# Running sums on VectorE in place of triangular products in a hybrid decoder step

## The chip, the cores and the metric

One Trainium2 chip, eight cores. All eight run the same program on their own share of the work; no core talks to another. The metric is the device time of the slowest core in microseconds, the median of three runs.

## The reference

One layer of a hybrid decoder: 256 prompt tokens and 8 samples of 8 new tokens, width 2048, float32. What the change touches are the sums of log decays over tokens. Cut to that:

```
h = rmsnorm(x) @ w_in          # q, k, v and gates of both branches
log_a = log_sigmoid(ga1 @ w_gla_a2 + b_gla_a) / 16     # per token, 4 heads x 128 features
lf    = log_sigmoid(ff + b_fox_f)                      # per token, 8 heads

# gated linear attention (GLA), chunk-wise, exact:
b = cumsum(log_a over tokens)
q_dec, k_inv, k_end = q*exp(b), k*exp(-b), k*exp(b_last - b)
o = q_dec @ S + causal(q_dec @ k_inv.T) @ v
S = S*exp(b_last) + k_end.T @ v

# forgetting attention (FoX): logit[t,s] = q_t.k_s/sqrt(d) + c_t - c_s
c = cumsum(lf over tokens)     # the samples also have 256 cached keys, values and lf by page
```

Then both branches are projected and merged, an output projection, a residual, a SwiGLU feed-forward of width 5632, and norms.

## The kernel before

Each core does 40 tokens to the end: 32 of the prompt's and the 8 of one sample. It computes keys and decays for all 256 prompt tokens (and its 8), since its 32 tokens look back on them. All activations stay in SBUF; the weights, some 256 MB, stream through a ring.

The ring is `weights_raw`: sixteen slots (`RAW`) of 512 KB, filled two at a time by the SyncE queue with 1 MB transfers (`load`, L400). A transfer is issued when both of its slots' former units are done (`units_done`). A unit is what TensorE does with one slot. `PLAN`, an order written out by hand, lists the units: keys of the first two heads (units 0 to 3), blocks of 512 output columns in 4 or 8 units each (4 to 21), keys (22, 23) and so on; later GLA values (`gv`), FoX values (`fv`), gates, the projections, the feed-forward. A key unit is eight products of 128 weights by 264 tokens, a block unit four of 40 tokens by 256 columns, on two halves of the array at once.

Every engine walks the same list of units in its own program order. Small work is hung between the units by constants (`AT_...`): TensorE does it after the unit of that number, ScalarE and VectorE have their part at that number plus one or more, and each waits for the others by semaphores. So an instruction that waits holds back everything behind it on its engine.

Around the change, in that order: after unit 3 the rows of the narrow projection are joined; VectorE forms `lf_rows`, 8 heads by 264 tokens, at 4. After unit 5 (`AT_ZA`) TensorE forms the input of the decay gate token by token, 128 tokens by 512 features; ScalarE (Abs, Exp, Ln: `softplus_minus`) and VectorE (`log_sigmoid`) make `la` of it, and `la_ready` is raised. After unit 13 (`AT_SUMS`) TensorE multiplies `la` by triangular matrices of ones out of the table `rules`: per head and feature the sum from each key to the start of the core's own 32 tokens (`R_M`), the sum to the end of the prompt for half a head (`R_END`), the samples' sums (`R_M_S`, `R_END_S`); `lf_rows` is transposed as well. ScalarE takes the exponentials out of PSUM at 14 (`decays_ready`): `k_dec`, `decay_q`, `k_end`, `k_end_s`. From unit 17 on (`AT_TOK`) TensorE transposes `x_in`, four tiles at a time in eight groups; ScalarE and VectorE copy the groups out in turn into `x_tok` through two banks, so the third group waits for the copy of the first. After unit 19 (`AT_FOX_SUMS`) TensorE forms the FoX sums, again by triangular matrices, of `lf_tok` and of the cached values `lf_past`; VectorE copies them to `fox_rows` and builds `c_rows` at 20. At `AT_QK` (34) the keys' decays are multiplied in.

The table `rules` is 128 partitions by 2376 columns of float32. ScalarE's queue issues it among the first transfers, and the residual's tokens (`resid`) behind it. TensorE needs it first after unit 3.

Of the kernel before, what the change touches and what calls it, by code (L numbers as in the profile page):

```python
# [14 lines left out]
P = 128  # L15
# [154 lines left out]
AT_SUMS = AT_ZA + 8  # L170
AT_FOX_SUMS = AT_SUMS + 6
AT_TOK = AT_SUMS + 4
# [8 lines left out]
R_M = 0  # L181
R_END = R_M + 2 * SEQ
R_LATER = R_END + 2 * SEQ
R_MASK = R_LATER + 2 * SEQ
R_KEEP = R_MASK + SEQ
R_MASK_S = R_KEEP + 2 * OWN
R_M_S = R_MASK_S + NT
R_END_S = R_M_S + NT
R_KEEP_S = R_END_S + NT
R_SEL = R_KEEP_S + NT  # L190
R_IDENT = R_SEL + 2 * P
# [15 lines left out]
narrow_ready lf_exp_ready lf_ready za_done la_exp_ready la_ready sums_done decays_ready  # L207
fox_sums_done fox_rows_ready key_read x_turned x_tok_act x_tok_dve
# [13 lines left out]
def hybrid_step(nc, xT, x_tokens, page_rows, row_in_page, cache_kT, cache_v, cache_lf, state_gla, g_final, gains_in, rules_in, a2_in, w_narrow,  # L222
# [27 lines left out]
    with ExitStack() as ctx:  # L250
# [39 lines left out]
        e_la = tok_flat[:, 8 * T:8 * T + 3 * GH * DK].rearrange("p (a b) -> p a b", a=3)  # L290
        early = flat(k_dec)
# [47 lines left out]
        lf_tok = sb("lf_tok", [P, 3, FH])  # L339
# [136 lines left out]
        def _(act):  # L476
# [17 lines left out]
            def decays(u):  # L494
                if u == AT_SUM + 1:
                    act.wait_ge(on["x_mean_ready"], 1)
                    rough_rstd(rstd_x[:, :], mean_x, "x_rstd_rough")
                if u == AT_JOIN + 1:
                    act.wait_ge(on["narrow_ready"], 1)
                    softplus_minus(e_f, z_f).then_inc(on["lf_exp_ready"], 1)  # L500
                if u == AT_ZA + 1:

                    act.wait_ge(on["za_done"], 1)
                    softplus_minus(e_la[:, 0:2, :], psum[:, 5:7, :])
                    softplus_minus(e_la[0:NT, 2, :], bank(7, 0, 512, NT)).then_inc(on["la_exp_ready"], 1)
                if u == AT_SUMS + 1:
                    act.wait_ge(on["sums_done"], 1)
                    of_prompt = psum[:, 5:7, :].rearrange("p b (h t) -> p (b h) t", h=2)
                    of_samples = bank3(MORE, SEQ, GH, 2 * NT)
                    of_sample, to_end_s = of_samples[:, :, 0:NT], of_samples[:, :, NT:2 * NT]  # L510
                    act.activation(k_dec[:, :, NT:T], of_prompt, ACT.Exp, scale=1.0 / 16)
                    act.activation(k_dec[:, :, 0:NT], of_sample, ACT.Exp, scale=1.0 / 16)
                    act.activation(decay_q[:, :, NT:MINE], of_prompt[:, :, 0:OWN], ACT.Exp, scale=-1.0 / 16)
                    act.activation(decay_q[:, :, 0:NT], of_sample, ACT.Exp, scale=-1.0 / 16)
                    act.activation(k_end[:, :], bank(MORE, 0, SEQ, ZDK), ACT.Exp, scale=1.0 / 16)
                    act.activation(k_end_s[:, :, :], to_end_s, ACT.Exp, scale=1.0 / 16)
                    at = SEQ + 2 * GH * NT
                    act.activation(lf_tok[:, 0:2, :], bank3(MORE, at, 2, FH), ACT.Copy)
                    act.activation(lf_tok[0:NT, 2, :], bank(MORE, at + 2 * FH, FH, NT), ACT.Copy).then_inc(on["decays_ready"], 1)
# [152 lines left out]
        def _(dve):  # L672
# [19 lines left out]

            def decays(u):
# [18 lines left out]
                if u == AT_JOIN + 1:  # L712
                    dve.wait_ge(on["lf_exp_ready"], 1)
                    log_sigmoid(lf_rows[:, :], z_f, e_f).then_inc(on["lf_ready"], 1)
                if u == AT_ZA + 2:
                    dve.wait_ge(on["la_exp_ready"], 1)
                    log_sigmoid(la[:, 0:2, :], psum[:, 5:7, :], e_la[:, 0:2, :])
                    log_sigmoid(la[0:NT, 2, :], bank(7, 0, 512, NT), e_la[0:NT, 2, :]).then_inc(on["la_ready"], 1)
                if u == AT_FOX_SUMS + 1:

                    dve.wait_ge(on["fox_sums_done"], 1)
                    dve.wait_ge(on["bias_rows_set"], 1)
                    dve.wait_ge(on["rules_landed"], 16)
                    dve.tensor_copy(fox_rows[0:FH, 0:2 * SEQ], bank(MORE, 0, 2 * SEQ, FH))
                    dve.tensor_copy(fox_rows[0:FH, 2 * SEQ:], bank(VALUES, 0, NT, FH))
                    dve.tensor_scalar(c_own[:, NT:MINE], bank(MORE, 0, OWN, FH), -1.0, None, ALU.mult)
                    link(dve.tensor_scalar(c_own[:, 0:NT], bank(VALUES, 0, NT, FH), -1.0, None, ALU.mult))
                    for g in range(GROUPS):
                        select = rule(R_SEL + P * g, P, FH).rearrange("p (j r) -> p j r", j=4)
                        for n, at in enumerate((NT, 0)):  # L730
                            dve.tensor_copy(c_rows[0:FH, g, n, :], rule(R_SEL + P * g, P, FH))
# [222 lines left out]
        def _(pe):  # L954
# [99 lines left out]
            def decays(u):  # L1054
# [27 lines left out]
                if u == AT_ZA:  # L1082

                    pe.wait_ge(on["narrow_ready"], 1)
                    pe.wait_ge(on["tok_rstd_ready"], 2)
                    pe.wait_ge(on["a2_landed"], 16)
                    for s in range(2):
                        add(bank(5 + s), ga1[:, NT + P * s:NT + P * s + P], a2, start=True, stop=True)
                    add(bank(7, 0, 512, NT), ga1[:, 0:NT], a2, start=True, stop=True).then_inc(on["za_done"], 1)
                if u == AT_SUMS:  # L1090

                    pe.wait_ge(on["la_ready"], 1)
                    pe.wait_ge(on["lf_ready"], 1)
                    for h in range(GH):
                        of_head = slice(DK * h, DK * h + DK)
                        for s in range(2):
                            add(bank(5 + h // 2, (h % 2) * SEQ, SEQ), la[:, s, of_head], rule(R_M + SEQ * s, SEQ), start=s == 0, stop=s == 1)
                    for s in range(2):
                        add(bank(MORE, 0, SEQ, ZDK), la[:, s, 0:ZDK], rule(R_END + SEQ * s, SEQ), start=s == 0, stop=s == 1)
                    for h in range(GH):  # L1100
                        of_head = slice(DK * h, DK * h + DK)
                        add(bank(MORE, SEQ + 2 * NT * h, 2 * NT), la[0:NT, 2, of_head], rule(R_M_S, 2 * NT, NT), start=True, stop=True)
                    at = SEQ + 2 * GH * NT
                    for s in range(2):
                        turn(bank(MORE, at + FH * s, FH), lf_rows[:, NT + P * s:NT + P * s + P], FH)
                    turn(bank(MORE, at + 2 * FH, FH, NT), lf_rows[:, 0:NT], FH).then_inc(on["sums_done"], 1)
                if u == AT_FOX_SUMS:
                    pe.wait_ge(on["decays_ready"], 1)
                    pe.wait_ge(on["lf_past_landed"], 16 * PAGES)
                    pe.wait_ge(on["key_read"], 2)  # L1110
                    for s in range(2):
                        add(bank(MORE, 0, SEQ, FH), lf_tok[:, s, :], rule(R_M + SEQ * s, SEQ), start=s == 0, stop=s == 1)
                    for s in range(2):
                        add(bank(MORE, SEQ, SEQ, FH), lf_past[:, s, :], rule(R_LATER + SEQ * s, SEQ), start=s == 0, stop=s == 1)
                    add(bank(VALUES, 0, NT, FH), lf_tok[0:NT, 2, :], rule(R_M_S, NT, NT), start=True, stop=True).then_inc(on["fox_sums_done"], 1)
# [204 lines left out]
def _rules(core):  # L1320

    start = OWN * core
    position = np.concatenate([np.arange(start, start + OWN), np.arange(0, start), np.arange(start + OWN, SEQ)])
    later, key = position[:, None], position[None, :]
    before = (key < later) & (later < start)
    within = (key >= start) & (key < start + OWN) & (later >= start) & (later <= key)
    sums = before.astype(np.float32) - within.astype(np.float32)
    to_end = (later > key).astype(np.float32)
    place = np.arange(SEQ)
    past = (place[:, None] > place[None, :]).astype(np.float32)  # L1330
# [8 lines left out]

    halves(R_M, sums)  # L1340
    halves(R_END, to_end)
    halves(R_LATER, past)
# [4 lines left out]
    out[0:NT, R_M_S:R_M_S + NT] = -(n[:, None] <= n[None, :]).astype(np.float32)  # L1347
    out[0:NT, R_END_S:R_END_S + NT] = n[:, None] > n[None, :]
    out[0:NT, R_KEEP_S:R_KEEP_S + NT] = n[:, None] <= n[None, :]
    for h in range(FH):  # L1350
        out[h, R_SEL + 32 * h:R_SEL + 32 * h + 32] = 1.0
# [7 lines left out]
def _lay_out(inputs):  # L1359
# [11 lines left out]
        "cache_kT": a["cache_k"][0].transpose(0, 3, 2, 1).reshape(POOL * DH, FH * PAGE),  # L1371
        "cache_v": a["cache_v"][0].reshape(POOL * PAGE, FH * DH),
        "g_final": _by_halves(np.broadcast_to(a["g_final"], (MINE, D))),
        "cache_lf": a["cache_lf"][0].reshape(POOL * PAGE, FH),
# [37 lines left out]
    for core in range(CORES):  # L1412
# [5 lines left out]
        if core % 2:  # L1418
# [4 lines left out]
            "page_rows": np.repeat(a["page_table"][core:core + 1], P, axis=0),  # L1423
# [51 lines left out]
```

## Time and profile before

| | us |
|---|---|
| median of 3 runs (lowest to highest) | 815.24 (813.35 to 839.37) |
| the profiled execution, device time | 812.32 |
| its span, core 5, the longest (cores 803.7 to 810.5) | 810.5 |
| TensorE busy | 622.2 |
| VectorE busy | 85.0 |
| ScalarE busy | 60.5 |
| moved by DMA | 265.10 MB, mean 327 GB/s |

The times of single instructions below come from the profiled execution; its device time is 1.8 us over the span. Busy times of engines overlap.

### The profile page before, as it was taken

To read this page: it belongs to the slowest core of one execution; us is meant where nothing else is said; L and a number is where in the kernel's file an instruction comes from. 1 tells how busy PE (TensorE), PEld (TensorE's weight loads), DVE (VectorE), ACT (ScalarE), POOL (GpSimd) and SP (SyncE) were. 2 spreads that over 40 slices of the span, in tenths; PEclk is the share of its full clock that TensorE was granted. 3 is DMA by queue.
4 is the path that set the end of the run, shared out by engine and by line. 5 is a ranking of instruction groups with operands and counts; after the bars stand their busy time and mean duration, and the time that the engine had idled before them with its cause. 6 is when DMAs were issued, how large, how long until landed. Compare 5 with 4: busy or idle time off the path is not lost.

```text
span 810.5 us, 10787 instructions; the slowest of 8 cores (803.7 to 810.5 us)
## 1 busy us (share of the span) xinstructions
PE 622.2 (77%) x4969; PEld 347.2 (43%) x4969; DVE 85.0 (10%) x187; ACT 60.5 (7%) x145; POOL 15.3 (2%) x29
## 2 busy tenths in 40 slices
PE   2999999999999999866666666666576666666665
PEld 1756664667676655433323332323232223323222
DVE  4112122121221300100000000000000000000002
ACT  4031010010100101000100000000000000000001
POOL 2200000000000000000000000000000000000000
PEclk7899999999999999999999999999999999999998
DMA  8999988999999989999999999999999999999993
GB/s 255 338 339 343 332 286 280 302 336 333 340 347 334 337 290 324 346 340 344 335 341 344 340 332 347 339 342 342 335 340 346 344 336 336 343 342 338 338 343 135
DMA packets 37883, 265.10 MB, mean 327 GB/s; under 512 B 4558, under 2 KB 4558, under 8 KB 6479
## 3 DMA queue, kind: packets, MB, share of 16 engines
q1 hardware_dynamic: 35973, 258.51, 94.0%
q0 software_dynamic: 1344, 4.01, 1.5%
q10 hardware_dynamic: 522, 1.91, 0.7%
q8 instruction: 39, 0.64, 0.3%
q14 instruction: 5, 0.04, 0.0%
HBM read 263.06 MB, written 1.34 MB: 326 GB/s over the span
## 4 chain that ended last, share of the span: by engine, by line
DMA 55%; PE 43%; SPq 0%; issue 0%; DVE 0%; ACT 0%; DVEq 0%
PE banks L956 42%; DMA weights_raw<-in_w_gate_up 31%; DMA weights_raw<-in_w_down 17%; DMA weights_raw<-in_w_out 5%; DMA weights_raw<-in_w_key 2%; PE banks L959 1%; SPq L404 0%; ACT y L645 0%; DVE y L753 0%; SPq L405 0%; ACT y L637 0%; DVE resid L908 0%; ACT rms L492 0%; ACT rms L491 0%; DVE rms L916 0%
## 5 line engine op out<-in xcount | busy, mean ns | idle before, releaser
L956 PE MATMUL banks<-weights_raw,area 128*40 128x256 f32 x2368 | 291.0, 389 | 163.1 <-DMA weights_raw<-in_w_gate_up 102.7
L956 PEld LDWEIGHTS banks<-weights_raw,area 128*40 128x40 f32 x2368 | 135.7, 118 | 313.8 <-DMA weights_raw<-in_w_gate_up 143.8
L956 PE MATMUL banks<-weights_raw,x_in 128*40 128x256 f32 (+2 forms) x1024 | 130.5, 425 | 0.9 <-DVE y L753 0.9
L956 PE MATMUL banks<-x_in,weights_raw 128*128 128x264 f32 x384 | 93.4, 403 | 13.9 <-DMA weights_raw<-in_w_key 13.9
L956 PEld LDWEIGHTS banks<-x_in,weights_raw 128*128 128x128 f32 x384 | 75.2, 199 | 30.7 <-DMA weights_raw<-in_w_key 14.4
L956 PEld LDWEIGHTS banks<-weights_raw,x_in 128*40 128x40 f32 (+2 forms) x1024 | 55.6, 115 | 43.6 <-issue 11.0
L858 DVE SCALAR_TENSOR_TENSOR y<-banks,rms,y 104x256 f32<-104x256 f32 x11 | 5.3, 483 | 376.2 <-PE banks L956 376.2
L956 PE MATMUL banks<-weights_raw,y 128*32 128x128 f32 (+2 forms) x416 | 30.0, 317 | 0.0
L956 PEld LDWEIGHTS banks<-weights_raw,y 128*32 128x32 f32 (+1 forms) x416 | 16.5, 112 | 19.4 <-issue 15.4
L614 ACT ACTIVATE y<-banks,rms 104x256 f32<-104x256 f32 x11 | 5.2, 476 | 202.2 <-PE banks L956 202.2
L956 PE MATMUL banks<-weights_raw,fox_in 128*40 128x256 f32 x128 | 14.8, 381 | 2.3 <-DMA weights_raw<-in_w_pb 2.3
L628 ACT ACTIVATE area<-banks 128x160 f32<-128x160 f32 x11 | 3.3, 304 | 172.3 <-PE banks L959 172.3
L956 PE MATMUL banks<-weights_raw,gla_in 128*40 128x256 f32 x128 | 16.0, 384 | 0.0
L956 PE MATMUL banks<-probs_t,x_tok 128*128 128x256 f32 x64 | 16.0, 392 | 0.0
L865 DVE RECIPROCAL gates<-exps 104x256 f32<-104x256 f32 x8 | 14.0, 1753 | 0.3
L956 PEld LDWEIGHTS banks<-probs_t,x_tok 128*128 128x128 f32 x64 | 11.5, 189 | 4.5 <-issue 3.2
L956 PE MATMUL banks<-mix,x_tok 128*128 128x192 f32 x64 | 12.5, 339 | 0.0
L956 PEld LDWEIGHTS banks<-mix,x_tok 128*128 128x128 f32 x64 | 10.2, 189 | 3.2 <-issue 3.2
L956 PEld LDWEIGHTS banks<-weights_raw,fox_in 128*40 128x40 f32 x128 | 7.6, 117 | 8.4 <-DMA weights_raw<-in_w_pb 3.1
L956 PEld LDWEIGHTS banks<-weights_raw,gla_in 128*40 128x40 f32 x128 | 7.0, 116 | 6.9 <-issue 2.9
L600 ACT ACTIVATE exps<-banks,rstd_tok 104x256 f32<-104x256 f32 x8 | 3.8, 475 | 76.2 <-PE banks L956 76.2
L753 DVE COPY y<-banks 128x384 f32<-128x384 f32 (+1 forms) x8 | 5.0, 625 | 34.6 <-PE banks L956 34.6
(220 smaller groups left out, 214.0 us busy)
## 6 DMA issues: line engine op xcount, KB each, us to landing
weights_raw<-in_w_gate_up SPq DMA_DIRECT2D x88, 1024.0 KB, 22.8
weights_raw<-in_w_down SPq DMA_DIRECT2D x44, 1024.0 KB, 22.8
weights_raw<-in_w_gates SPq DMA_DIRECT2D x32, 1024.0 KB, 12.9
weights_raw<-in_w_fox SPq DMA_DIRECT2D x24, 1024.0 KB, 15.3
weights_raw<-in_w_gla SPq DMA_DIRECT2D x16, 1024.0 KB, 9.7
weights_raw<-in_w_out SPq DMA_DIRECT2D x16, 1024.0 KB, 22.5
weights_raw<-in_w_pa SPq DMA_DIRECT2D x8, 1024.0 KB, 11.2
weights_raw<-in_w_pb SPq DMA_DIRECT2D x8, 1024.0 KB, 12.7
```

Source lines behind the costliest of these rows:

```text
L600: act.activation(exps[0:PAIR, j % 2, :], result, ACT.Exp, scale=rstd_tok[0:PAIR, 5:6]).then_inc(on["block_copied"], 1)
L614: act.activation(silu_g[:, 0, :], result, ACT.Silu, scale=rms[:, 0, 1:2]).then_inc(on["block_copied"], 1)
L628: act.activation(hidden[b % 2][:, :, :], turned(), ACT.Copy).then_inc(on["turned_copied"], 1)
L753: dve.tensor_copy(y[:, 2 * b:2 * b + 2, 0:width], bank3(5 + b % 2, 0, 2, width)).then_inc(on["y_ready_dve"], 1)
L858: dve.scalar_tensor_tensor(out=hidden_tok[:, b % 2, :], in0=result, scalar=rms[:, 0, 1:2], in1=silu_g[:, 0, :], op0=ALU.mult, op1=ALU.mult ...
L865: dve.reciprocal(gates[:, j - J_GATE_A, :], e).then_inc(on["gate_ready"], 1)
L956: return pe.matmul(out, lhsT, rhs, start=start, stop=stop, skip_group_check=True)
L959: return pe.transpose(out, in_, ident[0:rows, 0:rows])
```

## The change

The sums over tokens are made by VectorE with scans along the free axis, one feature per partition, so no triangles are needed. Four things follow.

The decay gate's input is computed feature by feature, with tokens as columns (`la_of`): four products of 256 columns and four of 8 in place of three of 512. The prompt's tokens are laid out in another order on each core: its own 32, then those before it backwards, then those after it backwards, so that each sum is a scan. The cached pages are laid out backwards too, on the host.

For each of four heads a scan of 224 elements and one of 40 fill `k_dec` with sums; four short instructions derive `k_end` and `k_end_s`. ScalarE's exponentials then run from SBUF, all of `k_dec` in one instruction, at the new `AT_EXPS` (14). The FoX sums are three scans of `lf_rows` at 4 and, for the cached values, one scan of 255 elements out of PSUM after two small transposes.

The places move: `AT_FOX_SUMS` from 19 to 11, `AT_TOK` from 17 to 13; `AT_SUMS` is gone. The token transposes wait for `la_ready` and no more for `decays_ready`. `rules` shrinks from 2376 to 1089 columns.

```diff
-AT_SUMS = AT_ZA + 8
-AT_FOX_SUMS = AT_SUMS + 6
-AT_TOK = AT_SUMS + 4
+AT_FOX_SUMS = AT_ZA + 6
+AT_TOK = AT_ZA + 8
+AT_EXPS = AT_ZA + 9
...
-                    softplus_minus(e_la[0:NT, 2, :], bank(7, 0, 512, NT)).then_inc(on["la_exp_ready"], 1)
-                if u == AT_SUMS + 1:
-                    act.wait_ge(on["sums_done"], 1)
...
-                    act.activation(k_dec[:, :, NT:T], of_prompt, ACT.Exp, scale=1.0 / 16)
-                    act.activation(k_dec[:, :, 0:NT], of_sample, ACT.Exp, scale=1.0 / 16)
...
+                    softplus_minus(e_la_s, bank3(7, 0, GH, NT)).then_inc(on["la_exp_ready"], 1)
+                if u == AT_EXPS:
+                    act.wait_ge(on["scans_ready"], 1)
+                    link(act.activation(decay_q[:, :, :], k_dec[:, :, 0:MINE], ACT.Exp, scale=-1.0 / 16))
+                    act.activation(k_end[:, :], k_end[:, :], ACT.Exp, scale=1.0 / 16)
+                    act.activation(k_end_s[:, :, :], k_end_s[:, :, :], ACT.Exp, scale=1.0 / 16)
+                    act.activation(flat(k_dec), flat(k_dec), ACT.Exp, scale=1.0 / 16).then_inc(on["decays_ready"], 1)
...
+            def minus_sums(out, steps_on, x):
+                return dve.tensor_tensor_scan(out, steps_on, x, 0.0, ALU.mult, ALU.subtract)
+            def sums_to_start(out, x, chain):
+                return dve.tensor_tensor_scan(out, x, chain, 0.0, ALU.add, ALU.mult)
...
                     log_sigmoid(lf_rows[:, :], z_f, e_f).then_inc(on["lf_ready"], 1)
+                    dve.wait_ge(on["lf_ready"], 1)
+                    dve.wait_ge(on["bias_rows_set"], 1)
+                    dve.wait_ge(on["rules_landed"], 16)
+                    minus_sums(fox_rows[0:FH, 0:OWN], ones[0:FH, 0:OWN], lf_rows[:, NT:MINE])
+                    minus_sums(fox_rows[0:FH, 2 * SEQ:], ones[0:FH, 0:NT], lf_rows[:, 0:NT])
+                    sums_to_start(fox_rows[0:FH, OWN:SEQ], lf_rows[:, MINE - 1:T - 1], rule(R_CHAIN, SEQ - OWN, FH))
                 if u == AT_ZA + 2:
                     dve.wait_ge(on["la_exp_ready"], 1)
-                    log_sigmoid(la[:, 0:2, :], psum[:, 5:7, :], e_la[:, 0:2, :])
-                    log_sigmoid(la[0:NT, 2, :], bank(7, 0, 512, NT), e_la[0:NT, 2, :]).then_inc(on["la_ready"], 1)
+                    for n in range(2):
+                        log_sigmoid(la_of[:, 2 * n:2 * n + 2, NT:T], bank3(5 + n, 0, 2, SEQ), e_la[:, n, :]...)
+                    log_sigmoid(la_of[:, :, 0:NT], bank3(7, 0, GH, NT), e_la_s).then_inc(on["la_ready"], 1)
+                    dve.wait_ge(on["la_ready"], 1)
+                    for h in range(GH):
+                        sums_to_start(k_dec[:, h, MINE:T], la_of[:, h, MINE - 1:T - 1], rule(R_CHAIN, SEQ - OWN))
+                        scanned = minus_sums(k_dec[:, h, 0:MINE], rule(R_STEP, MINE), la_of[:, h, 0:MINE])
+                    link(scanned)
...
+                                             op0=ALU.mult, op1=ALU.add)
+                    dve.tensor_tensor(k_end_s[:, :, :], k_dec[:, :, 0:NT], ..., ALU.subtract).then_inc(on["scans_ready"], 1)
                 if u == AT_FOX_SUMS + 1:
-                    dve.wait_ge(on["fox_sums_done"], 1)
...
+                    dve.wait_ge(on["lf_past_turned"], 1)
+                    dve.tensor_tensor_scan(fox_rows[0:FH, SEQ + 1:2 * SEQ], bank(MORE, 0, SEQ - 1, FH), ones[0:FH, 0:SEQ - 1], 0.0, ALU.add, ALU.mult)
...
-                    for s in range(2):
-                        add(bank(5 + s), ga1[:, NT + P * s:NT + P * s + P], a2, start=True, stop=True)
-                    add(bank(7, 0, 512, NT), ga1[:, 0:NT], a2, start=True, stop=True).then_inc(on["za_done"], 1)
-                if u == AT_SUMS:
...
+                    for h in range(GH):
+                        add(bank(5 + h // 2, (h % 2) * SEQ, SEQ), a2[:, DK * h:DK * h + DK], ga1[:, NT:T], start=True, stop=True)
+                    for h in range(GH):
+                        last = add(bank(7, NT * h, NT), a2[:, DK * h:DK * h + DK], ga1[:, 0:NT], start=True, stop=True)
+                    last.then_inc(on["za_done"], 1)
                 if u == AT_FOX_SUMS:
-                    pe.wait_ge(on["decays_ready"], 1)
+                    pe.wait_ge(on["la_ready"], 1)
                     pe.wait_ge(on["lf_past_landed"], 16 * PAGES)
...
+                    for s in range(2):
+                        last = turn(bank(MORE, P * s, P, FH), lf_past[:, s, :])
+                    last.then_inc(on["lf_past_turned"], 1)
...
                     if u == AT_TOK + b:
-                        pe.wait_ge(on["decays_ready"], 1)
+                        pe.wait_ge(on["la_ready"], 1)
```

## Rows read from the trace of the kernel before

**Rows 1.** The cores: span and mean granted TensorE clock.
```profile
core 5: 810.5 us, clock 0.975
```

**Rows 2.** Chain that ended last, core 5: start us, us, what.
```profile
4.08 15.36 DMA weights_raw<-in_w_key
...
19.48 40.43 PE banks L956 x237
...
331.20 19.99 DMA weights_raw<-in_w_out
```

**Rows 3.** Stretches of core 5: busy by engine, then clock, DMA share, GB/s.
```profile
100.00:120.00 20.00, 20.00 (x143) 13.83 (x143) 3.87 (x10) 2.83 (x7) 0.00 (x0) 1.00 0.89 292
120.00:140.00 20.00, 20.00 (x184) 9.11 (x183) 3.49 (x8) 1.76 (x4) 0.00 (x0) 1.00 0.83 274
140.00:160.00 20.00, 20.00 (x185) 12.74 (x185) 4.16 (x7) 1.85 (x5) 0.60 (x1) 1.00 0.91 299
...
280.00:300.00 20.00, 19.13 (x167) 11.71 (x167) 2.74 (x5) 1.39 (x3) 0.00 (x0) 1.00 0.86 297
...
340.00:800.00 460.00, 297.03 (x2412) 139.54 (x2410) 11.65 (x30) 15.13 (x40) 0.00 (x0) 0.99 0.99 338
```

**Rows 4.** Weight transfers issued at 48.5 and 116.5 us: count, KB, us to landing.
```profile
weights_raw<-in_w_key SPq DMA_DIRECT2D x1, 1024.0 KB, 16.5
...
weights_raw<-in_w_fox SPq DMA_DIRECT2D x1, 1024.0 KB, 5.2
```

**Rows 5.** TensorE of core 5 in order of time: start us, us, what.
```profile
42.61 2.93 PE L956 MATMUL banks<-k_dec 17*128 17x512 f32 x6
...
45.47 8.79 PE L956 MATMUL banks<-weights_raw,x_in 128*40 128x256 f32 x64
...
54.19 5.72 PE L956 MATMUL banks<-rules,la 128*128 128x256 f32 x28
...
59.99 0.40 PE L959 MATMUL banks<-rules,tok 104*128 104x104 f32 x2
...
63.90 0.66 PE L959 MATMUL banks<-rules,x_in 128*128 128x128 f32 x4
...
67.06 1.03 PE L956 MATMUL banks<-rules,lf_tok 128*8 128x256 f32 x4
...
...
69.01 0.66 PE L959 MATMUL banks<-rules,x_in 128*128 128x128 f32 x4
...
72.84 3.75 PE L956 MATMUL banks<-x_in,weights_raw 128*128 128x264 f32 x16
```

**Rows 6.** ScalarE and VectorE of core 5 in order of time.
```profile
34.88 0.43 DVE L684 SCALAR_TENSOR_TENSOR rstd_x<-y,rstd_x 128x264 f32<-128x264 f32 x1
...
45.57 1.02 ACT L486 ACTIVATE x_tok<-banks 128x1024 f32<-128x1024 f32 x1 [2.30 <-PE banks L956]
...
48.68 0.57 ACT L486 ACTIVATE x_tok<-banks 8x512 f32<-8x512 f32 x1
...
50.60 1.81 DVE L691 SCALAR_TENSOR_TENSOR la<-banks,x_tok 128x1024 f32<-128x1024 f32 x2 [6.41 <-ACT x_tok L488]
...
61.01 0.19 ACT L512 ACTIVATE k_dec<-banks 128x32 f32<-128x32 f32 x1
...
64.59 0.69 ACT L527 ACTIVATE x_tok<-banks,rstd_tok 128x512 f32<-128x512 f32 x1 [2.72 <-PE banks L959]
```

**Rows 7.** The costliest groups, VectorE's reciprocal: busy us, mean ns.
```profile
L865 DVE RECIPROCAL gates<-exps 104x256 f32<-104x256 f32 x8 | 14.0, 1753 | 0.3
```

**Rows 8.** DMA queues of core 5 from 15 to 19.4 us: packets, MB, share.
```profile
q10 hardware_dynamic: 87, 0.83, 49.2%
q1 hardware_dynamic: 95, 0.67, 48.8%
```

**Rows 9.** Stretch of core 5; the granted clock is the third figure from the end.
```profile
45.50:54.00 8.50, 8.50 (x65) 4.48 (x64) 1.81 (x2) 5.26 (x7) 0.00 (x0) 0.80 0.98 343
```

**Rows 10.** TensorE of core 3 in order of time.
```profile
43.67 7.11 PE L956 MATMUL banks<-weights_raw,x_in 128*40 128x256 f32 x64
```

More of the change, by code:

```diff
@@ L178 @@
 AT_FOX = [end + 3 for end in FV_END]
[L181 to L184, printed above, removed]
+R_MASK = 0
 R_KEEP = R_MASK + SEQ
 R_MASK_S = R_KEEP + 2 * OWN
[L187 to L191, printed above, removed]
+R_KEEP_S = R_MASK_S + NT
+R_CHAIN = R_KEEP_S + NT
+R_STEP = R_CHAIN + SEQ - OWN
+R_NOT_AFTER = R_STEP + MINE
+R_LAST = R_NOT_AFTER + SEQ
+R_IDENT = R_LAST + 1
 R_PAIR = R_IDENT + P
@@ L206 @@
 x_mean_ready x_rstd_rough rstd_ready narrow_done narrow_scaled join_done tok_rstd_done tok_rstd_ready
-narrow_ready lf_exp_ready lf_ready za_done la_exp_ready la_ready sums_done decays_ready
-fox_sums_done fox_rows_ready key_read x_turned x_tok_act x_tok_dve
+narrow_ready lf_exp_ready lf_ready za_done la_exp_ready la_ready scans_ready decays_ready
+lf_past_turned fox_rows_ready key_read x_turned x_tok_act x_tok_dve
 gla_qk_ready gla_attn_done mix_attn_ready mix_kend_ready y_done y_ready_act y_ready_dve
@@ new lines, in decays @@
+                    log_sigmoid(la_of[:, :, 0:NT], bank3(7, 0, GH, NT), e_la_s).then_inc(on["la_ready"], 1)
[4 more added lines that the diff above has]
+                    link(scanned)
+                    behind = gla_stat[0:ZDK, 0, 0:1]
@@ new lines, in decays @@
+                    link(dve.tensor_tensor(behind, k_dec[0:ZDK, 0, T - 1:T], la_of[0:ZDK, 0, T - 1:T], ALU.add))
+                    link(dve.scalar_tensor_tensor(out=behind, in0=behind, scalar=rule(R_LAST, 1, ZDK), in1=k_dec[0:ZDK, 0, MINE - 1:MINE],
+                                                  op0=ALU.mult, op1=ALU.subtract))
+                    dve.scalar_tensor_tensor(out=k_end[:, :], in0=rule(R_NOT_AFTER, SEQ, ZDK), scalar=behind, in1=k_dec[0:ZDK, 0, NT:T],
+                                             op0=ALU.mult, op1=ALU.add)
@@ new lines, in decays @@
+                    dve.tensor_tensor(k_end_s[:, :, :], k_dec[:, :, 0:NT], k_dec[:, :, NT - 1:NT].to_broadcast([P, GH, NT]), ALU.subtract
+                                      ).then_inc(on["scans_ready"], 1)
+                if u == AT_FOX_SUMS + 1:
+                    dve.wait_ge(on["lf_past_turned"], 1)
+                    dve.wait_ge(on["ones_ready"], 1)
+                    dve.tensor_tensor_scan(fox_rows[0:FH, SEQ + 1:2 * SEQ], bank(MORE, 0, SEQ - 1, FH), ones[0:FH, 0:SEQ - 1], 0.0, ALU.add, ALU.mult)
+                    dve.tensor_scalar(c_own[:, NT:MINE], fox_rows[0:FH, 0:OWN], -1.0, None, ALU.mult)
+                    link(dve.tensor_scalar(c_own[:, 0:NT], fox_rows[0:FH, 2 * SEQ:], -1.0, None, ALU.mult))
@@ L1086, in decays @@
                     pe.wait_ge(on["a2_landed"], 16)
-                    for s in range(2):
-                        add(bank(5 + s), ga1[:, NT + P * s:NT + P * s + P], a2, start=True, stop=True)
-                    add(bank(7, 0, 512, NT), ga1[:, 0:NT], a2, start=True, stop=True).then_inc(on["za_done"], 1)
-                if u == AT_SUMS:
[L1092 to L1095, printed above, removed]
-                        for s in range(2):
[L1097 to L1106, printed above, removed]
@@ L1107, in decays @@
-                if u == AT_FOX_SUMS:
-                    pe.wait_ge(on["decays_ready"], 1)
[L1109 to L1115, printed above, removed]
+                    for h in range(GH):
+                        add(bank(5 + h // 2, (h % 2) * SEQ, SEQ), a2[:, DK * h:DK * h + DK], ga1[:, NT:T], start=True, stop=True)
@@ L1322, in _rules @@
     start = OWN * core
[L1323 to L1330, printed above, removed]
+    position = np.concatenate([np.arange(start, start + OWN), np.arange(start - 1, -1, -1), np.arange(SEQ - 1, start + OWN - 1, -1)])
     queries = position[0:OWN]
@@ L1338, in halves @@
             out[:, at + s * m.shape[1]:at + (s + 1) * m.shape[1]] = m[P * s:P * s + P]
-    halves(R_M, sums)
-    halves(R_END, to_end)
-    halves(R_LATER, past)
     halves(R_KEEP, keep.astype(np.float32))
@@ L1346, in _rules @@
         out[32 * j:32 * j + NT, R_MASK_S:R_MASK_S + NT] = np.where(n[None, :] <= n[:, None], 0.0, NEVER)
-    out[0:NT, R_M_S:R_M_S + NT] = -(n[:, None] <= n[None, :]).astype(np.float32)
-    out[0:NT, R_END_S:R_END_S + NT] = n[:, None] > n[None, :]
     out[0:NT, R_KEEP_S:R_KEEP_S + NT] = n[:, None] <= n[None, :]
-    for h in range(FH):
-        out[h, R_SEL + 32 * h:R_SEL + 32 * h + 32] = 1.0
+    others = position[OWN:]
+    out[:, R_CHAIN:R_CHAIN + SEQ - OWN] = (others != start - 1) & (others != SEQ - 1)
+    out[:, R_STEP:R_STEP + MINE] = np.arange(MINE) != NT
+    out[:, R_NOT_AFTER:R_NOT_AFTER + SEQ] = position < start + OWN
+    out[:, R_LAST] = position[-1] >= start + OWN
     out[:, R_IDENT:R_IDENT + P] = np.eye(P)
@@ L1422, in _lay_out @@
             "xT": x.reshape(T, KT, P).transpose(2, 1, 0),
-            "page_rows": np.repeat(a["page_table"][core:core + 1], P, axis=0),
+            "page_rows": np.repeat(a["page_table"][core:core + 1, ::-1], P, axis=0),
             "state_gla": state.transpose(1, 0, 2),
```

32 lines of the change are left out of this document (10 added, 22 removed).

## The prediction

> **What bounds the kernel now.** I read the cores first: all eight run the same program, the profiled core is the longest at 810.5 us, and the execution took 812.3 us, so 1.8 us lie around the span [rows 1]. Second, the chain that ended last [rows 2]. The reader is to see two regimes. Until 19.4 us the chain waits for the first key weights; from there to about 331 us it runs on TensorE alone; from 331 us each link is a weight transfer. Third, the DMA share slice by slice [rows 3]. From 340 us to 800 us the DMA engines are busy 0.99 of the time at 338 GB/s, and so they are in nearly all of the slices before, but between 100 and 160 us they fall to 292, 274 and 299 GB/s, and between 280 and 300 us to 297. Against some 340 GB/s this is (48 + 66 + 41)/340 x 20 = 9.1 us and 43/340 x 20 = 2.5 us of transfer time that nobody used. So the end is the time for 265 MB at full rate plus the holes, and TensorE makes the holes: the sixteen weight slots are handed back when TensorE has finished a unit. Fourth, therefore, the time from issue to landing [rows 4]: a transfer issued at 48.5 us sits in a queue and lands 16.5 us later; one issued at 116.5 us lands after 5.2 us, because nothing is ahead of it. In the holes TensorE is late, and every microsecond it is earlier is a microsecond earlier for everything after, as long as there are holes left. The change acts at 41 to 72 us, ahead of both holes.
>
> **TensorE's part, removed and added.** The products with the triangles start at 54.19 us, and the next work (the turn of the first block) at 59.99 us: 5.80 us go, the turns of the log forget values among them [rows 5]. The attention's sums go from 67.06 us to the next transposes at 69.01 us: 1.95 us go. Together 7.75 us. What comes in is two transposes of an 8-column tile; four transposes take 0.66 us, 0.15 each, so 0.3 us. The gate input product changes shape: three products of 512 columns in 2.93 us become four of 256 columns and four of 8. By columns that is 4 x 256 against 3 x 512, two thirds or 1.9 us; but the removed group shows that products of a few columns cost what their weight load costs, near 0.2 us each, 0.9 for four. I take no difference (bounds: 0.9 us gained, 0.5 lost). The token transposes are moved up by four units, not added to. Net on TensorE: 7.75 - 0.3 = 7.45, with the gate input's bounds some 7.4 to 8.3; I take 7.6. All of it lies on the path: in that stretch TensorE is busy throughout.
>
> **The new waits.** TensorE now waits for the log decays (the signal la_ready) after unit 11, two units earlier than it did; queued behind are all later weight units. On core 5 ScalarE's three passes over the prompt run from 45.57 to 48.7 us as before; the samples' three passes shrink from 8x512 at 0.57 us and more to 128x32 at 0.19 us, so they end at about 49.4 us and not 50.6; VectorE's pair, 1.81 us before, becomes some 1.4, so la_ready comes at about 50.8 us [rows 6]. TensorE gets there at 45.47 + 6/8 x 8.79 = 52.1 us: no wait. On a core whose clock isn't low in that stretch (core 3, 7.11 us for the eight [rows 10]) it would be there at 50.8: none either.
>
> The second wait is longer in the making. The third group of token transposes needs ScalarE's copy of the first; that copy is queued behind ScalarE's four exponentials; these wait for VectorE's scans. No row shows a scan. The nearest is a two-operand VectorE instruction, 0.43 us for 264 elements [rows 6]; the dearest per element is the reciprocal, 1.753 us for 256 or 6.8 ns each [rows 7]. A scan must have its last result before the next, so I take twice the two-operand rate: 2.1 ns per element, the eight scans (4 x 264 elements) 2.2 us plus 0.07 each to start, 2.8 us, done at 53.6. Four short instructions, two of them linked: 1.0, 54.6. Exponentials: 160 columns with a link 0.35, then 0.3 and 0.1, then 1056 columns at the 1.02 us of 1024: 56.4. The copy, 0.69: 57.1. TensorE is there at 52.1 + 0.3 + two units 1.8 + the block's turn 0.3 + twice (0.6 + 0.9) = 57.5 us. No wait on core 5; on a core that isn't slowed by the low clock TensorE is there 1.3 us too early. I charge 0.3 us. At the plain two-operand rate it is nought, at the reciprocal's rate the scans take 7.8 us in place of 2.8, the copy comes at 62.1, TensorE waits 4.6 us, and VectorE's scan of the cached sums (255 elements, 1.7 us) with the row instructions behind it makes the next copy 1.3 us late as well: 5.9 us.
> The Trainium skill, "DVE: opcode table, instruction layouts, handler registers and perf-mode slots", section 6 (Datapath and trigger behaviour), says that the built-in scan loses a bubble to every element and runs at half throughput. No row here shows it. It speaks against replacing parallel products by scans, but by it the sum would be the one above, no other.
>
> The other moves are covered. The attention's own three scans sit on VectorE at unit 4, ahead of the second key's copy; about 1 us; TensorE doesn't ask for that copy until unit 22. The wait for the turned cache values on VectorE at unit 12 holds back only the copies already counted. The pool queue's instructions are the same. Faster TensorE could run into weights that haven't landed: it starts the first key unit of this stretch (unit 22) at 72.8 us [rows 5], its weights land at 48.5 + 16.5 = 65.0 us [rows 4], and it will want them at 72.8 - 7.6 + 1.8 = 67.0 (1.8 for three transposes that stood behind it), so 2 us are left, and 3.9 with the smaller table.
>
> **The smaller table.** 2376 columns become 1089, 9504 bytes a partition become 4356: 0.66 MB less, 1.95 us at 338 GB/s. As bytes these are worth nothing while there are holes. But the table travels beside the first key weights, for which everything waits until 19.4 us: from 15 to 19.4 us the table's queue moved 0.83 MB and the weights' 0.67 MB [rows 8]. In descriptors (one partition's share of a transfer) that is 87 of 9504 bytes against 82 of 8192: the queues take turns by descriptor. With 4356 bytes, 82 turns carry 82 x 12548 = 1.03 MB, 3.0 us at 341 GB/s in place of 4.4: 1.4 us. If the turns went by bytes, the residual behind the table would fill the gap and the gain were nought; the most is 1.95. I take 1.4.
>
> **The sum.** 7.6 + 1.4 - 0.3 = 8.7 us off 812.3 gives 803.6 for the profiled execution. The median shown is 2.9 us above that execution; the same 8.7 off 815.24 gives 806.5. It can't be much more: holes of 9.1 + 2.5 and 1.95 us of bytes cap the gain at 13.6 us, and the holes must be left for the shift to pass through, 11.6 against 8.7, which they are. One uncertainty goes both ways: on core 5 a piece of the units ahead of the triangles runs at the low one of the clock's two levels (granted 0.80 in the mean; 1.2 GHz for a part, 2.4 for the rest) and eight units take 8.79 us, on core 3 they take 7.11 [rows 9, 10]. Such a piece may go or come on any core: plus or minus 1.7.
>
> **The rivals.**
> (a) The transfers hide it. For it: 327 GB/s mean, share 0.99 or 1.00 outside four slices; if HBM, not the empty queue, made the holes, an earlier TensorE only lengthens the queue. Against: 5.2 us to landing inside the hole. Then 0 to 2 us are won: 814.3. Chance 0.10.
> (b) VectorE's scans run at the reciprocal's rate: TensorE waits 5.9 us, 9.0 - 5.9 = 3.1 won: 812.1. For it: each scan is serial. Against: only that one operation of VectorE is so dear. Chance 0.12.
> (c) More than forecast: the low stretches go, and TensorE is never kept waiting: 9.0 + 0.5 + 1.7 = 11.2, at most 13.6: 802 to 804. Chance 0.09.
> (d) Slower. The chain scans, exponentials, copy, transposes becomes the bound at TensorE's third token group. It decides from the point where its waits pass 9.0 us in sum, which by the working above is at some 9 ns an element (1056 elements ahead of the first copy, 255 ahead of the second); at 20 ns the waits are 18.5 and 4.7 us and the kernel loses about 14 us: 829. For it: nothing in the rows but that no scan is there. Chance 0.03.
> The forecast, 804 to 809, has 0.66.
>
> **How the numbers follow.** A measurement of this kernel can tell about 2%, 16 us, from no change. The cap of 13.6 us lies under that, so faster by over 2% needs something not in the rows: 0.03. Slower by over 2% is the far part of (d) or something unseen: 0.03. Within 2%: 0.94. The range goes from 802.5, which takes in most of (c), to 812.5, which takes in (b) and leaves (a) and (d) out.
>
> **What would show it.** The first key unit starting near 18 us on core 5, and some 1.4 us earlier on the others. No products with the rules as moving operand between the units of 45 to 70 us but the two small transposes. GB/s between 100 and 160 us still short of 340, by some 2 us in sum rather than 9; the hole before 300 us still there, some 9 us sooner. A scan of 224 elements near 0.6 us. The first transfer link of the chain at 322 us rather than 331. I am wrong if TensorE shows an idle time of over a microsecond at the transposes, if the hole at 100 to 160 us closes without the end coming sooner, or if the rate after 340 us differs.

## The result and the profile after

| | before | after |
|---|---|---|
| median of the runs, us | 814.33 (4 runs) | 805.43 (4 runs) |
| ratio, undisturbed runs | | 0.9895, 95% interval 0.9872 to 0.9917 |
| profiled execution, us | 812.32 | 805.38 |
| its longest span, us | 810.5 (core 5) | 803.4 (core 5) |
| mean span of the eight cores, us | 806.9 | 800.8 |

(One more run of the kernel before came with the result, so its median is 814.33 and not 815.24.) In each series some executions had one die or both slowed by a few per cent; the ratios leave them out, and of e2, whose profile had cores 0 and 1 slowed, the means below are of the other six cores. A later series had the changed kernel again, at 0.9911 (0.9887 to 0.9936). The gain is 1.0% in the mean of the two, some 8 us, where 8.7 were forecast.

The chain that ended last, core 5 (start us, us, what), to be held against [rows 2]:

```profile
3.29 13.88 DMA weights_raw<-in_w_key
17.22 32.71 PE banks L973 x203
...
321.85 19.40 DMA weights_raw<-in_w_out
```

The same two regimes, the second one 9.3 us sooner: TensorE starts 2.26 us earlier and hands over to the transfers at 321.85 us. Of the 2.26 us, 0.79 are that the key weights happened to be issued earlier on this core; from issue to landing they take 13.88 us and not 15.36.

Stretches of core 5: busy times by engine, then granted clock, DMA share and GB/s, against [rows 3]:

```profile
100.00:120.00 20.00, 20.00 (x152) 12.35 (x151) 5.79 (x12) 2.43 (x6) 0.00 (x0) 1.00 1.00 335
120.00:140.00 20.00, 20.00 (x162) 11.22 (x160) 2.38 (x6) 1.06 (x2) 0.60 (x1) 1.00 0.94 306
140.00:160.00 20.00, 20.00 (x187) 11.62 (x184) 4.64 (x9) 3.36 (x10) 0.00 (x0) 0.91 1.00 321
...
280.00:300.00 20.00, 19.12 (x292) 11.54 (x296) 1.76 (x3) 1.56 (x3) 0.00 (x0) 1.00 0.92 304
...
340.00:790.00 450.00, 284.56 (x2342) 133.42 (x2338) 10.82 (x28) 14.64 (x38) 0.00 (x0) 1.00 0.99 338
```

The first hole has shrunk from 9.1 us of lost transfer time to (5 + 34 + 19)/340 x 20 = 3.4 us; the second is 2.1 and was 2.5; the rate at the end is the same 338 GB/s. So 5.7 + 0.4 us come from the holes and 1.95 from the bytes of the table, 8.1 in sum, where this core's span is 7.1 us shorter.

TensorE of core 5 in order of time (start us, us), against [rows 5]:

```profile
40.15 2.78 PE L973 MATMUL banks<-k_dec 17*128 17x256 f32 x16
42.86 7.07 PE L973 MATMUL banks<-weights_raw,x_in 128*40 128x256 f32 x48
49.85 0.38 PE L976 MATMUL banks<-rules,lf_past 128*8 128x128 f32 x2
50.17 1.93 PE L973 MATMUL banks<-weights_raw,x_in 128*40 128x256 f32 x16
52.02 0.66 PE L976 MATMUL banks<-rules,x_in 128*128 128x128 f32 x4
...
65.10 7.30 PE L973 MATMUL banks<-x_in,weights_raw 128*128 128x264 f32 x32
...
94.40 1.57 PE L973 MATMUL banks<-mix,x_tok 128*128 128x192 f32 x8
```

There is nothing of the triangles left, and TensorE is busy without a gap from its start to the mix. The products of the mix, which open the first hole, start 9.34 us sooner on this core (103.74 us before), 7.75 us in the mean of the eight. An estimate of how the 7.75 us divide: for each core (1 - granted clock) times the length of the stretch from its first key weights to the mix is what the low clock took, 3.4 us in the mean before and 2.7 after, so 0.7 us. (For core 5 in [rows 9] this gives 8.5 x 0.20 = 1.7 us, and against core 3 in [rows 10] the same units took 8.79 - 7.11 = 1.7 longer.) The earlier start is 1.0 us, all idle time of TensorE in between costs 0.6, and 6.7 us are left for the work that went.

ScalarE and VectorE of core 5, the new instructions (start us, us), against [rows 6]:

```profile
46.07 0.18 ACT L485 ACTIVATE x_tok<-banks 128x32 f32<-128x32 f32 x1
...
46.81 1.39 DVE L682 SCALAR_TENSOR_TENSOR la<-banks,x_tok 128x512 f32<-128x512 f32 x3 [4.26 <-ACT x_tok L487]
48.23 0.62 DVE L690 TENSOR_TENSOR_SCAN k_dec<-la,rules 128x224 f32<-128x224 f32 x1
48.77 0.22 DVE L686 TENSOR_TENSOR_SCAN k_dec<-rules,la 128x40 f32<-128x40 f32 x1
48.91 0.60 DVE L690 TENSOR_TENSOR_SCAN k_dec<-la,rules 128x224 f32<-128x224 f32 x1
...
51.90 0.67 DVE L742 TENSOR_TENSOR_SCAN fox_rows<-banks,ones 8x255 f32<-8x255 f32 x1
...
52.82 1.07 ACT L510 ACTIVATE k_dec<-k_dec 128x1056 f32<-128x1056 f32 x1
...
53.80 0.67 ACT L518 ACTIVATE x_tok<-banks,rstd_tok 128x512 f32<-128x512 f32 x1
```

The scans run from 48.23 to 50.94 us, and ScalarE's copy ends at 54.5, before TensorE asks for it at 55.4. On cores 0, 1, 4 and 6, where the granted clock is 1.00 from 43 to 50 us (0.76 to 0.81 on the other four), TensorE gets there first. Core 0 (the idle time before the instruction and its releaser in brackets), in three places:

```profile
55.11 0.63 PE L976 MATMUL banks<-rules,x_in 128*128 128x128 f32 x4 [0.77 <-ACT x_tok L518]
...
59.33 0.85 PE L973 MATMUL banks<-weights_raw,x_in 128*40 128x256 f32 x6 [0.43 <-DMA weights_raw<-in_w_fox]
...
81.16 3.16 PE L973 MATMUL banks<-x_in,weights_raw 128*128 128x264 f32 x13 [0.88 <-DMA weights_raw<-in_w_key]
```

The first is the wait that I had priced at up to 1.3 us; the other two, on cores 0 and 1 in this profile and on five cores in the profile of the last series, are new: TensorE has caught up with the transfers.

### The profile page after: what moved, and what is told of

Its sections match the earlier page's. It is cut to its first block, busy times and chain, and to the rows that moved or that the text cites. A ratio compares the mean times of both kernels' runs of the same rounds, so it can differ in the third digit from the quotient of the medians.

```text
span 803.4 us, 10740 instructions; the slowest of 8 cores (795.8 to 803.4 us)
## 1 busy us (share of the span) xinstructions
PE 612.6 (76%) x4940; PEld 342.0 (43%) x4940; DVE 88.8 (11%) x202; ACT 59.4 (7%) x141; POOL 15.3 (2%) x29
## 4 chain that ended last, share of the span: by engine, by line
DMA 56%; PE 43%; SPq 0%; issue 0%; DVE 0%; ACT 0%; DVEq 0%
PE banks L973 42%; DMA weights_raw<-in_w_gate_up 31%; DMA weights_raw<-in_w_down 17%; DMA weights_raw<-in_w_out 5%; DMA weights_raw<-in_w_key 2%; PE banks L976 1%; SPq L403 0%; ACT y L636 0%; DVE y L770 0%; ACT y L628 0%; SPq L404 0%; DVE resid L925 0%; ACT rms L490 0%; ACT rms L491 0%; DVE rms L933 0%
## 5 line engine op out<-in xcount | busy, mean ns | idle before, releaser
L973 PEld LDWEIGHTS banks<-weights_raw,x_in 128*40 128x40 f32 (+2 forms) x1024 | 55.4, 115 | 43.0 <-issue 10.8
L973 PEld LDWEIGHTS banks<-weights_raw,y 128*32 128x32 f32 (+1 forms) x416 | 16.5, 112 | 19.4 <-issue 15.4
## 6 DMA issues: line engine op xcount, KB each, us to landing
weights_raw<-in_w_gla SPq DMA_DIRECT2D x16, 1024.0 KB, 17.2
```

The source lines that it names most:

```text
L973: return pe.matmul(out, lhsT, rhs, start=start, stop=stop, skip_group_check=True)
```

## The experiments

All ratios are to the kernel before on the same chip in the same series. One table ahead of the runs; the starts and the rates are means over the cores of one profiled execution.

| kernel | TensorE starts, us | mix starts, us | GB/s 100 to 160 us | GB/s 270 to 310 us | ratio (95%) |
|---|---|---|---|---|---|
| before | 19.25 | 102.4 | 295 | 322 | 1 |
| after, first series | 18.27 | 94.65 | 326 | 320 | 0.9895 (0.9872 to 0.9917) |
| after, last series | 17.90 | 94.56 | 325 | 324 | 0.9911 (0.9887 to 0.9936) |
| e1 table wide | 18.93 | 96.70 | 325 | 313 | 0.9934 (0.9903 to 0.9965) |
| e2 products early | 18.11 | 101.5 | 292 | 322 | 0.9995 (0.9981 to 1.0009) |
| e3 products mid | 18.17 | 94.59 | 327 | 276 | 0.9996 (0.9977 to 1.0015) |
| e4 products late | 18.04 | 94.98 | 322 | 316 | 0.9902 (0.9871 to 0.9932) |
| e5 scans twice | 17.79 | 97.06 | 313 | 305 | 0.9938 (0.9926 to 0.9951) |
| e6 before, small table | 17.98 | 101.33 | 291 | 319 | 0.9988 (0.9976 to 0.9999) |
| e7 exponentials late | 17.94 | 94.49 | 325 | 320 | 0.9911 (0.9885 to 0.9936) |
| e8 start early | 17.38 | 93.36 | 332 | 319 | 0.9897 (0.9876 to 0.9917) |
| e9 mix half | 17.65 | 94.22 | 337 | 326 | 0.9877 (0.9856 to 0.9898) |
| e10 start early, exponentials late | 17.40 | 93.58 | 329 | 321 | 0.9900 (0.9880 to 0.9919) |
| e11 tokens back | 17.81 | 94.79 | 323 | 318 | 0.9915 (0.9899 to 0.9932) |

**Where TensorE's time counts.** The same 17 products of 128 weights by 256 columns, with unused results, in three places of the changed kernel (e3 and e4 write to another bank, and e3 first waits for the GLA output to be ready, which costs no idle time in its trace of core 5):

```diff
+                if u == 12:            # e2; 120 in e3, 300 in e4
+                    for _ in range(17):
+                        add(bank(6, 0, SEQ), ones[:, 0:P], ones[:, 0:SEQ], start=True, stop=True)
```

> The changed kernel with 17 products of 128 by 256 columns (7.3 us of TensorE, result unused) after unit 12, where the triangular products were. My theory: TensorE's lead at 100 us is what was won, so the end comes back by 5.5 to 7.3 us, to 811 to 813 us, with the hole at 100 to 160 us as deep as before. Rival (the transfers decide, and the win came from the smaller table alone): 805 to 807 us.

> The same 17 products, but after unit 120, between the two holes, at some 220 us. My theory: the hole before 300 us is TensorE's too, so it grows by nearly all of the 7.3 us less the queue's slack there; 5 to 7 us later, 810.5 to 812.5 us. Rival (only the first hole matters, later the queue of transfers covers TensorE): under 1 us.

> The same 17 products after unit 300, in the feed-forward, where TensorE waits for every weight transfer. Both theories but one: no change, 805 to 806 us, since the wait for the transfer shrinks by what the products take. If TensorE's time counted everywhere it would be 812.5 us.

They are there and take 7.6 us in all three, each float32 product with two records; core 5 of e3 and of e4, in order of time:

```profile
226.42 7.61 PE L973 MATMUL banks<-ones 128*128 128x256 f32 x34
```
```profile
499.67 7.61 PE L973 MATMUL banks<-ones 128*128 128x256 f32 x34
```

At 50 us they take back the whole gain (0.9995) and the first hole is as deep as before; core 5 of e2 over 100 to 160 us, where before had 288 GB/s in the same stretch:

```profile
100.00:160.00 60.00, 60.00 (x504) 35.22 (x504) 12.08 (x24) 6.62 (x15) 0.60 (x1) 1.00 0.88 292
```

At 226 us, between the holes, they cost as much (0.9996), now in the second hole, 236 GB/s in place of 304; core 5 of e3:

```profile
280.00:300.00 20.00, 19.12 (x196) 11.51 (x199) 2.74 (x5) 1.20 (x2) 0.00 (x0) 1.00 0.65 236
```

At 500 us they cost nothing (0.9902). So TensorE's time counts at 50 and at 226 us, ahead of each hole, and not at 500 us in the feed-forward; the rival that the table won it all is out, and so is the one that only the first hole matters. Against the changed kernel's two series they cost 6.8 to 8.2 us in either of these places, the upper end of what I expected or just over.

**The table alone, from both sides.** e1 pads the new table to the old width; e6 lets the old kernel use one triangle for three, so that its table has 1096 columns.

```diff
-R_ALL = R_PAIR + PAIR
+R_ALL = R_PAIR + PAIR + 1287        # e1
...
-R_END = R_M + 2 * SEQ
-R_LATER = R_END + 2 * SEQ
+R_END = R_M                         # e6; R_SEL = R_M as well
+R_LATER = R_M
...
```

> The changed kernel, its rules table padded with 1287 unused columns to the old 2376. My theory (TensorE's lead and the earlier first key weights add up, both pass through the transfer holes): TensorE starts 1.4 us later than in the changed kernel and the end is 1.0 to 1.5 us later, 806.6 us. Rival (the table's bytes count as such, the start doesn't): the start stays and the end is up to 1.95 us later because 0.66 MB more are moved. Rival (the holes hide both): no change in time.

> The kernel before with one triangle in the place of three and the head selection on top of it, so that the table has 1096 columns and all products stay (the sums and so the outputs are wrong). What the table alone is worth: TensorE starts 1.0 us earlier and the end comes 1.0 to 1.4 us earlier than before. Rival (the triangles' products are all of the gain): no change. Rival (the bytes are worth more than the start): 2 us or more.

In the kernel before, the small table is worth 0.12% (0.01 to 0.24), 1.0 us: just the earlier start, as expected. In the changed kernel the wide one seems to cost more than expected: 0.9934 against 0.9902 of e4 in the same series (which can't be told from the changed kernel), 2.6 us where 1.0 to 1.5 were expected. The intervals overlap, so the size is open; that it costs something rests on the mean span of the cores over the three runs of each behind these ratios, 801.6 against 799.1 us. Core 4 of e1:

```profile
67.04 7.39 PE L973 MATMUL banks<-x_in,weights_raw 128*128 128x264 f32 x32 [0.46 <-DMA weights_raw<-in_w_key]
...
83.24 6.94 PE L973 MATMUL banks<-x_in,weights_raw 128*128 128x264 f32 x30 [1.45 <-DMA weights_raw<-in_w_key]
```

Before the change TensorE waited for no transfer between 25 and 126 us on any core; here it does on six of eight, 0.62 us in the mean. But the changed kernel itself does so on two cores in its first profile (0.23 us in the mean) and on five in its last (0.45), so the table adds little to these waits. The mix starts 2.1 us later in e1 than in the changed kernel's first profile, and most of that is the clock: from 43 to 50 us it is low on seven cores of e1 and on four of the changed kernel. Core 0, the changed kernel and then e1 (the granted clock is the third figure from the end):

```profile
43.00:50.00 7.00, 6.99 (x64) 3.88 (x66) 2.71 (x8) 4.06 (x7) 0.00 (x0) 1.00 1.01 337
```
```profile
43.00:50.00 7.00, 7.00 (x52) 3.79 (x51) 2.73 (x8) 3.68 (x6) 0.00 (x0) 0.76 1.00 345
```

By the estimate used above the low clock took 3.9 us in e1 against 2.7, so 1.2 of the 2.1 us; the later start is 0.7, and TensorE's whole idle time differs by 0.1 (0.71 against 0.62). What the start costs, e6 shows; that the table's bytes cost anything beyond it is not.

**VectorE's scans.**

```diff
                     for h in range(GH):
+                        sums_to_start(y_flat[:, T * h + MINE:T * h + T], la_of[:, h, MINE - 1:T - 1], rule(R_CHAIN, SEQ - OWN))
+                        minus_sums(y_flat[:, T * h:T * h + MINE], rule(R_STEP, MINE), la_of[:, h, 0:MINE])
```

> The changed kernel, each of the eight scans over the decays done twice (the first time into memory that nobody reads), 2.6 us more on VectorE. My theory: VectorE's scans are just covered, so the third group of token transposes now waits some 2.5 us more than in the changed kernel (0 to 0.8 there), and half to all of it reaches the end: 807 to 808 us. Rival (VectorE has slack and hides it): no wait over 1 us and no change in time.

0.9938, 2.2 to 3.5 us later than the changed kernel in its two series. The mean span of the cores says the same: 802.1 us over the runs behind its ratio, against 800.1 for e7 of the same series, which can't be told from the changed kernel. The wait has grown from a mean of 0.4 us to 2.4; on core 1 from 0.8 to:

```profile
55.98 0.63 PE L978 MATMUL banks<-rules,x_in 128*128 128x128 f32 x4 [3.36 <-ACT x_tok L518]
```

The scans stand right at the edge of the path: of the first 2.7 us all but 0.4 are covered, and of the 2.6 us that are added 2.0 appear as wait. The mix starts 2.4 us later. Besides the wait the clock was lower: on cores 2 and 6, where TensorE had stood idle for 3.4 us, the granted clock from 50 to 60 us is 0.80 and 0.78; on core 1, after the same idle time, it is 1.00.

**Is there more to win?** e7 and e11 take the wait for ScalarE's copy away, e8 the table and the residual's tokens out of the way of the first weights, e10 is e7 and e8; e9 leaves out half of the keys in the linear attention's mix, so its attention output isn't the reference's.

```diff
-AT_EXPS = AT_ZA + 9
+AT_EXPS = AT_ZA + 17                # e7, e10
...
-AT_TOK = AT_ZA + 8
+AT_TOK = AT_ZA + 12                 # e11
...
-                if c == 2:
-                    act.dma_start(rules[:, :], rules_in).then_inc(on["rules_landed"], 16)
-                    act.dma_start(resid[:, :, :], x_tokens).then_inc(on["resid_landed"], 16)
+            act.wait_ge(landed[0], 16)  # e8, e10
+            act.dma_start(rules[:, :], rules_in).then_inc(on["rules_landed"], 16)
+                if u == 50:
+                    act.dma_start(resid[:, :, :], x_tokens).then_inc(on["resid_landed"], 16)
...
-                                for s in range(2):
+                                for s in range(1 + n):      # e9, n == 0: the linear attention
...
```

> The changed kernel with ScalarE's exponentials behind its copies of the tokens (unit 22 in place of 14). The wait of 0.8 us at the third transposes goes on the cores that have it; what TensorE wins there it then waits for at the key weights of unit 32 on most of them. My theory: 0 to 0.5 us earlier than the changed kernel. Rival (that wait counts in full): 0.8 us.

> The changed kernel with the table issued only when the first key weights have landed and the residual's tokens only at unit 50, inside the first hole. My theory: TensorE starts 1.5 to 2.5 us earlier, the residual's 0.43 MB cost nothing, and the end comes 1.5 to 3 us earlier than in the changed kernel: 802.5 to 804 us. Rival (the holes are used up on the way, the transfers decide): under 1 us.

> The changed kernel with the second half of the keys left out of the linear attention's mix (eight groups of products at half their length, some 6 us less TensorE inside the first hole; the attention's output is not the reference's). My theory: what is left of the holes caps what TensorE can still win, 2.5 us in the first and 2.2 in the second, so 2.5 to 4.5 us earlier than the changed kernel. Rival (TensorE's time still counts one to one): 6 us.

> Table after the first key weights, residual's tokens at unit 50, and ScalarE's exponentials behind the tokens' copies, together. My theory: 1.0 to 2.5 us earlier than the changed kernel, the exponentials' place adding 0 to 0.5 us to the early start. Rival (nothing left to win): the same as the changed kernel.

> The changed kernel with the token transposes where they were, from unit 17. My theory: no wait for ScalarE's copy, and the three groups that fall among the key units take 0.43 us rather than 0.58, so TensorE reaches the mix products 0.5 us earlier on the cores that didn't wait and 1.2 us earlier on those that did; 0 to 1 us at the end. Rival (the earlier place is what lets it win): 1 to 2 us later.

By their times e7, e8, e10 and e11 can't be told from the changed kernel; e8 and e10, from which I had expected 1.0 to 3 us, lie between 0.4 us behind it and 1.1 ahead. e8 starts 0.5 to 0.9 us earlier than it and not 1.5 to 2.5; what still holds up the first weights may be the inputs ahead of them in the queue, but no run takes those away. e7 removes the wait for ScalarE; one core now waits 0.58 us for VectorE's copy, the other of the two. e11 removes it too and has 1.2 us of waits for weights in its place, so the mix starts 0.1 to 0.2 us later than in the changed kernel and not earlier, as I had expected. In the mean span of the cores, over the runs behind the ratios, e11 is 1.5 us longer than the changed kernel of the same series (801.6 against 800.1 us). By that measure the rival is nearer: the earlier place of the transposes is worth something. e9 takes 6 us of TensorE out of the first hole and wins 1.5 to 2.8 us over the changed kernel in its two series, at the low end of what I expected or under it. The first hole is closed in it; core 5 of e9:

```profile
100.00:160.00 60.00, 59.08 (x479) 33.81 (x476) 13.77 (x30) 6.46 (x18) 1.28 (x2) 0.97 1.00 337
```

So the rival "one to one", 6 us, is out beyond this point, and for this stretch the changed kernel has come within some 3 us of what less work for TensorE gives. None of the versions that compute the whole reference beats it measurably.

## Why the prediction was right, and where it missed

**The bound and the way of the gain.** Right, and shown by e2 to e4: the time lost in the holes is TensorE's, and the lead passes through both. Rival (a), that HBM makes the holes, falls with it: e9 moves the same weights at 337 GB/s over the stretch where the kernel before had 288 on core 5.

**The sum.** 7.6 + 1.4 - 0.3 = 8.7 was forecast and 8.6 (6.8 to 10.4) measured, or 7.2 in the second series. The terms are less exact than their sum: as measured in the means of the cores they are 6.7 for TensorE's work, 1.0 for the start and 0.6 for all its waits, 7.1 us, and 0.7 us at the mix came from cores that ran less at the low clock. That seems to be luck: in the profiles of the changed kernel's other versions, e1 to e5 and e7 to e11, the same estimate lies between 2.5 and 3.9 us, and the kernel before has 3.4.
- The triangles: 5.80 and 1.95 us went. The two small transposes take 0.32, as said. The gate input takes 2.71 us, from 40.15 to 42.86, where it took 2.86: 0.15 won, inside the bounds. (Those bounds on 7.45 give 6.9 to 8.3 and not "7.4 to 8.3"; the 7.6 that I took is about their middle.)
- "The token transposes are moved up by four units, not added to" missed. From the first block unit after the gate input to the mix, core 5 needed 58.27 us before and 51.54 after: 6.73 won where 7.45 was the sum. Before, two of the eight groups stood behind key units and pushed the next one back by 0.43 and 0.53 us; now all stand behind block units and take 0.58. And the block units between them take 0.99 us each, where the four ahead of the first group, in a row, had taken 0.90 (60.31 to 63.90 us). That is 0.6 of the missing 0.7 us. The mean of the cores, 6.7, says the same.
- The start: 1.4 was forecast. On core 5 the landing took 1.48 us less. In the mean of the cores TensorE starts 1.0 us earlier in this profile and 1.3 in e6, with starts that spread over some 3 us from core to core. The queues of core 5 from 15 to 17.2 us (packets, MB, share), against [rows 8], again take turns by descriptor, 58 of 4356 bytes against 55 of 8192 (0.45 MB; the other nine packets are of 4 bytes):

```profile
q1 hardware_dynamic: 64, 0.45, 61.5%
q10 hardware_dynamic: 58, 0.25, 35.9%
```

The Trainium skill, "DMA: Bandwidth & Descriptors", under Queues, rings and completion order, lets each DMA engine take turns between queues by packets of several descriptors; in equal counts, 58 against 55, the trace agrees; how many descriptors go in one turn it doesn't show.
- The wait at the third transposes: none on core 5 as worked out, 0.77 us on the four cores where the clock wasn't low. The 1.3 us of the prediction are how much sooner TensorE gets there on such a core; against the copy at 57.1 us its own times give 57.1 - (57.5 - 1.3) = 0.9. Mean 0.39, charged 0.3.

**The scans.** Taken at twice the two-operand rate, 2.1 ns per element. Measured 0.60 us for 224 and 0.22 for 40, which is 0.38/184 = 2.07 ns each. A two-operand instruction takes 1.26 us for 1056 elements and 0.43 for 264, 1.04 ns each. The Trainium skill's half throughput ("DVE: opcode table, instruction layouts, handler registers and perf-mode slots", section 6, Datapath and trigger behaviour) is what the trace shows. Rivals (b) and (d) fall with it; e5 shows that (b)'s mechanism is real and begins where the scans do: at 5.4 us of scans it cost 2.2 to 3.5 us.

**The margin to the weights** missed. I looked at unit 22 alone and found 2 us, 3.9 with the small table; there the earlier start of 1.4 us was forgotten, which brings TensorE forward as well and leaves 2.5. The tightest place is another, the key weights of unit 32: TensorE waits there for 0.88 us on core 0 and 0.49 on core 1, and on five cores in the last series. These waits lie ahead of the mix and are in the 7.75 us already. In this pair of profiles the mean span gained 6.2 us; over the runs behind the last series' ratio it gained 7.7 (807.8 against 800.1 us). So how much of the lead at the mix is lost behind it stays open.

**The holes.** Some 2 us were to be left of the first one, 3.4 are on core 5; the mean over the cores is (340 - 326)/340 x 60 = 2.5. The second stayed. The cap of 13.6 us was not reached: e9, with 6 us less of TensorE, stands at 0.9877, 10 us below the kernel before.

**The table's bytes.** "Worth nothing while there are holes" agrees with the kernel before: e6 won 1.0 us (0.1 to 1.9) where TensorE starts 1.3 us earlier. For the changed kernel e1 leaves it open: its 2.6 us hold the start and a lower clock, and the interval is as wide as the effect.

## What to carry to other kernels

When a ring of transfers is full in the mean but shows holes, find who hands the slots back in the holes: work removed ahead of them counts in full within the noise, also 50 us ahead, until the holes are closed or the engine meets the data; the same work behind them is free. So the same 7.6 us of an engine can cost nothing in one place and 7 to 8 us in another, and each margin has to be looked at for all the units in between, not for the first. Moving serial sums to an idle engine pays if its result is wanted late; on the chain of a two-bank copy they are covered only up to an edge, and here the scans stood within a microsecond of it.

## What the runs showed of the hardware that was not expected

The granted clock of some cores stays at 0.81 for some 160 us from about 290 us on. In the profile of before this is so on cores 0 and 1 and in that of after on six. Core 3 of the changed kernel, its chain from 300 us:

```profile
305.70 11.45 PE banks L973 x136
...
346.01 20.87 DMA weights_raw<-in_w_out
```

against 9.53 us for the same 136 products on core 5. TensorE hands over to the transfers at 346 us there and at 322 on core 5, yet the spans are 802.8 and 803.4 us: from there on the transfers set the pace on both, and the slower TensorE doesn't show in the span. In e4's profile it is on cores 0 and 1, and in those of the other runs on none, the changed kernel's second one among them; what brings it on, no run here shows.
